# Expert weight loads from two queues, with written-out expert loops on ScalarE and VectorE

**Profiler page.** One profiled execution on the slowest core, in us unless ns is written; L12 is line 12 of the kernel. 1 busy time (PEld: TensorE's weight loads), 2 busy tenths in 40 slices (PEclk: granted clock), 3 DMA queues, 4 the chain that ended last, 5 costly groups with the idle time before them and its releaser, 6 DMA issues.

```text
span 1767.7 us, 20486 instructions
## 1 busy us (share of the span) xinstructions
PE 1586.3 (90%) x7570; PEld 1300.0 (74%) x7571; DVE 1249.4 (71%) x923; ACT 972.1 (55%) x762; POOL 84.4 (5%) x66
## 2 busy tenths in 40 slices
PE   0464979997987799999899999999999999999996
PEld 0343868886876688888688788788788788788884
DVE  7997354455554444445588888888888888887885
ACT  4242344334454143443477677676776777677673
POOL 4760000000000000000000000000000000000000
PEclk9986989998989599999999999999999999999998
DMA  5027645553532155555499899899899999999990
GB/s 123 1 39 213 231 132 190 190 191 132 189 120 72 36 166 190 176 192 190 159 355 376 301 362 380 308 369 376 307 370 340 332 379 334 335 370 338 353 373 35
DMA packets 189410, 425.29 MB, mean 241 GB/s; under 512 B 15376, under 2 KB 18448, under 8 KB 189328
## 3 DMA queue, kind: packets, MB, share of 16 engines
q1 hardware_dynamic: 188640, 421.99, 68.2%
q0 software_dynamic: 720, 2.62, 0.5%
HBM read 419.08 MB, written 1.05 MB: 238 GB/s over the span
## 4 chain that ended last, share of the span: by engine, by line
PE 80%; DVE 11%; issue 4%; ACT 3%; SPq 1%; DMA 1%; DVEq 0%; POOL 0%; ACTq 0%; POOLq 0%
PE ps L1201 25%; PE ps L1203 25%; PE ps L1202 25%; PE ps L1231 2%; PE ps L1455 2%; DVE s_ring L886 1%; ACT high L532 1%; DVE s_ring L882 1%; PE ps L1534 1%; DVE low L922 1%; DVE s_work L886 1%; SPq L341 1%; DVE s_work L882 1%; DVE xn L990 1%; DVE x L992 1%
## 5 line engine op out<-in xcount | busy, mean ns | idle before, releaser
L922 DVE TENSOR_TENSOR low<-raw,high 128x2048 fp32r<-128x2048 f32 x393 | 896.2, 2290 | 359.4 <-ACT high L532 358.8
L532 ACT ACTIVATE high<-raw 128x2048 fp32r<-128x2048 f32 x393 | 752.3, 1916 | 359.1 <-PE ps L1203 337.0
L1201 PE MATMUL ps<-high,xT_hi 128*128 128x512 f32 x1376 | 549.8, 400 | 14.9 <-issue 5.7
L1203 PE MATMUL ps<-high,xT_lo 128*128 128x512 f32 x1376 | 540.8, 393 | 0.0
L1202 PE MATMUL ps<-low,xT_hi 128*128 128x512 f32 x1376 | 540.6, 393 | 0.0
L1201 PEld LDWEIGHTS ps<-high,xT_hi 128*128 128x128 f32 x1376 | 261.6, 190 | 71.5 <-issue 7.9
L1203 PEld LDWEIGHTS ps<-high,xT_lo 128*128 128x128 f32 x1376 | 261.3, 190 | 55.7
L1202 PEld LDWEIGHTS ps<-low,xT_hi 128*128 128x128 f32 x1376 | 261.8, 190 | 54.0 <-issue 1.4
L1201 PE MATMUL ps<-high,hidT_hi 128*128 128x512 f32 x592 | 233.0, 394 | 3.7 <-DVE hidT_lo L940 3.7
L1203 PE MATMUL ps<-high,hidT_lo 128*128 128x512 f32 x592 | 231.2, 391 | 0.0
L1202 PE MATMUL ps<-low,hidT_hi 128*128 128x512 f32 x592 | 231.2, 391 | 0.0
(11 more groups left out here) (275 smaller groups left out, 901.3 us busy)
## 6 DMA issues: line engine op xcount, KB each, us to landing
raw<-in_moe_w SPq DMA_DIRECT2D x336, 1024.0 KB, 5.7
raw<-in_ffn_w SPq DMA_DIRECT2D x31, 1024.0 KB, 5.1
raw<-in_s_w_glu SPq DMA_DIRECT2D x8, 1024.0 KB, 10.2
raw<-in_w_kv SPq DMA_DIRECT2D x8, 1024.0 KB, 5.0
raw<-in_w_q SPq DMA_DIRECT2D x4, 1024.0 KB, 5.1
raw<-in_w_o SPq DMA_DIRECT2D x4, 1024.0 KB, 5.1
raw<-in_ffn_w SPq DMA_DIRECT2D x4, 512.0 KB, 4.5
gain_a<-in_norms POOLq DMA_DIRECT2D x3, 512.0 KB, 4.1
```

Of the source, the lines that this page charges most:

```text
L532: nc.scalar.activation(high[:, n % SPLIT, :], raw[:, n % RING, :], ACT.Copy)\
L922: TT(low[:, n % SPLIT, :], raw[:, n % RING, :], high[:, n % SPLIT, :].bitcast(F32), ALU.subtract)\
L1201: mm(out, left[0], right[0], start=first, stop=False)
L1203: return mm(out, left[1], right[0], start=False, stop=last)
```

**Starting point.**

| What | Value |
|---|---|
| median of 3 runs | 1766.04 us (1766.01 to 1766.48) |
| profiled execution: its own time, its span | 1769.45 us, 1767.7 us |
| TensorE busy | 1586.3 us, 90% of the span |
| VectorE busy | 1249.4 us, 71% |
| ScalarE busy | 972.1 us, 55% |
| load queue q1: data, share of the 16 DMA engines | 421.99 MB, 68.2% |
| chain that ended last: TensorE, VectorE, issue, ScalarE | 80%, 11%, 4%, 3% |

**Reference program.**

```python
def expert_block(args):
    xb, e = args
    return jnp.dot(jax.nn.silu(jnp.dot(xb, w1[e])) * jnp.dot(xb, w3[e]), w2[e])
# w1, w3: (8, 1024, 3584), w2: (8, 3584, 1024), float32
...
logits = jnp.dot(t, w_router).astype(jnp.float32) + b_router.astype(jnp.float32)
top_v, top_e = lax.top_k(logits, MOE_TOPK)      # MOE_TOPK = 2
top_w = jax.nn.softmax(top_v, axis=-1)
```

**Modification.** SyncE now issues all loads of the first nine pieces of expert 0 and after them every even piece of each expert (counted from 0); the other odd pieces are issued by ScalarE, right after its cast of the piece six places earlier, with the same wait on `low_ready` before each. The loops over experts on ScalarE and VectorE become Python loops, so that their code is written out seven times; those of SyncE (from expert 1 on) and TensorE stay hardware loops.

```diff
+        def expert_load(eng, i, c):
+            kind, j, k = ORDER[c]
+            n = MOE0 + c
+            w = a[f"moe_{kind}"][0, i:i + 1] if isinstance(i, int) else a[f"moe_{kind}"][0, bass.ds(i, 1)]
+            ...
+            eng.wait_ge(sem("low_ready"), i * PER_EXPERT + n - RING + 1)
+            eng.dma_start(piece(raw[:, n % RING, :], n, kind == "w2"),
+                          src.rearrange("o (k p) n -> p (o k) n", p=P)).then_inc(landed[n % RING], 16)
...
-            with sp.Fori(0, E) as i:
-                for c, (kind, j, k) in enumerate(ORDER):
-                    ...
+            for c in range(PER_EXPERT):
+                if c % 2 == 0 or c < SPLIT + RING - 1:
+                    expert_load(sp, 0, c)
+            with sp.Fori(1, E) as i:
+                for c in range(0, PER_EXPERT, 2):
+                    expert_load(sp, i, c)
...
+            def make_high_and_load(n, i, last=False):
+                make_high(n, i)
+                c = n - MOE0 + RING - 1
+                if c % 2 and c < PER_EXPERT:
+                    expert_load(act, i, c)
+                elif c % 2 and not last:
+                    expert_load(act, i + 1, c - PER_EXPERT)
...
-                swiglu(i * STEPS + FFN_STEPS, i, expert_pieces(make_high, i, SPLIT), ORDER, MOE0, UNITS, blocks,
+                swiglu(i * STEPS + FFN_STEPS, i, expert_pieces(make_high_and_load, i, SPLIT), ORDER, MOE0, UNITS, blocks,
...
-                walk = expert_pieces(make_high, i, FIRST_UP + SPLIT - 2)
+                walk = expert_pieces(make_last if last else make_high_and_load, i, FIRST_UP + SPLIT - 2)
...
-            with act.Fori(0, E - 1) as i:
+            for i in range(E - 1):
...
-            with dve.Fori(0, E - 1) as i:
+            for i in range(E - 1):
```

More of the change, by code:

```diff
@@ L307, in expert_pieces @@
             return Splitter(make, MOE0 + at, MOE0 + PER_EXPERT + SPLIT, i)
+        def expert_load(eng, i, c):
+            kind, j, k = ORDER[c]
+            n = MOE0 + c
+            w = a[f"moe_{kind}"][0, i:i + 1] if isinstance(i, int) else a[f"moe_{kind}"][0, bass.ds(i, 1)]
+            if kind == "w2":
+                at = j * BK + k * 2 * P
+                src = w[:, at:at + 2 * P, :]
+            else:
+                src = w[:, 4 * k * P:4 * (k + 1) * P, j * BK:(j + 1) * BK]
+            eng.wait_ge(sem("low_ready"), i * PER_EXPERT + n - RING + 1)
+            eng.dma_start(piece(raw[:, n % RING, :], n, kind == "w2"),
+                          src.rearrange("o (k p) n -> p (o k) n", p=P)).then_inc(landed[n % RING], 16)
         block = ctx.enter_context(nc.Block())
@@ L535, in _, with make_last @@
             pieces = Splitter(make_high, 0, MOE0 + SPLIT)
+            def make_high_and_load(n, i, last=False):
[5 more added lines that the diff above has]
+                    expert_load(act, i + 1, c - PER_EXPERT)
+            def make_last(n, i):
+                make_high_and_load(n, i, last=True)
             def high_of_xT(name):
```

**Forecast.** The prediction took TensorE to set the pace in the experts. From 1766 us it took 1 us for shorter waits and added 2 us for misses on ScalarE, about 1767 us, with a range of 1762 to 1796 us.

**Effect.** The kernel needs nearly the same time, 0.21% more.

| | before | after |
|---|---|---|
| median | 1766.03 us (20 runs, 1762.93 to 1769.05) | 1768.05 us (20 runs, 1765.89 to 1774.52) |
| ratio after / before | | 1.0021, 95% interval 1.0013 to 1.0029 |
| profiled execution: its own time, its span | 1769.45 us, 1767.7 us | 1771.13 us, 1769.4 us |

The kernel became slower by about 0.2%, and its times spread wider: the slowest run lies 8.6 us above the fastest, against 6.1 us before. The ratio is larger than that of the two medians (1.0011), because the slower runs lean to the long side: the means are 1765.92 us and 1769.38 us, 3.5 us apart.

What follows compares the result with a forecast made beforehand.

Steps and rivals of the forecast that it cites:

- What TensorE's bound leaves to win: In the experts: TensorE is busy 119.76 of 120 us, so only its own idle time could be won; about 1 us expected.
- loads don't bind: Load queue in the experts: 695 of 890 us spent waiting for free slots, so a second queue only fills a full ring.
- its waits for VectorE's hidden tiles: TensorE in the 890 us stretch: waits of 5.3 and 2.7 us; halving them would win 4 us, about 1 expected.
- The load issues on ScalarE: After every second cast on ScalarE: one issue, at most 0.69 us, just fits 0.80 us of idle time.
- this term of 2 us: Load issues on ScalarE: an allowance of 2 us added to the time for occasional misses.
- The step that failed: TensorE in the experts: its own program, with one 5.7 us gap ahead of a matmul, is left alone by the change.
- The strongest way to the other side: Written-out code on ScalarE or VectorE: first entry stalls each of seven passes, 7 x 4.5 = 31 us, ending near 1798 us.

**Why the prediction came out as it did.**

**What TensorE's bound leaves to win.** The prediction said that TensorE is busy for all but 0.24 us of 120 us in the experts, that loads don't bind, and that about 1 us of its waits for VectorE's hidden tiles could be won. That was right, and the size too (its stretch was the best one: in those beside it TensorE idles for 0.7 us). Where the changed kernel runs without long jumps of TensorE (below), the wait for `hidT_lo`, 1.2 us in five passes, is gone, that for `late` grew from 2.4 to 2.7 us, and a pass over an expert takes 126.1 us instead of 126.3 us. With only the loops written out the pass is 126.1 us as well, so the gain is theirs. The second load queue wins nothing: the first already spent 695 us of 890 us waiting for free slots.

**The load issues on ScalarE.** The prediction bounded one issue by 0.69 us, found that it just fits the 0.80 us of idle time between two casts, and allowed 2 us for misses. An issue takes 0.37 us, as this timeline of ScalarE in the changed kernel shows, and the next cast still starts after the same 0.80 us that end with TensorE:

```profile
1304.00 1.92 ACT L540 ACTIVATE high<-raw 128x2048 fp32r<-128x2048 f32 x1 [0.80 <-PE ps L1224]
1306.72 1.92 ACT L540 ACTIVATE high<-raw 128x2048 fp32r<-128x2048 f32 x1 [0.80 <-PE ps L1224]
1308.28 0.37 ACTq L320 DMA_DIRECT2D raw<-in_moe_w  x1
1309.44 1.92 ACT L540 ACTIVATE high<-raw 128x2048 fp32r<-128x2048 f32 x1 [0.80 <-PE ps L1224]
```

The casts stand 2.72 us apart as before, and a pass lasts 126.1 us with the issues on ScalarE and 126.1 us with all of them left on SyncE, so there were no such misses; this term of 2 us should have been zero.

**The step that failed.** The prediction took TensorE's own program for something that the change leaves alone, and so out of the sum. Its instructions are indeed the same, but not the way they are fetched. A sign of it stood in the kernel before, in the one gap of TensorE that the prediction read and set aside:

```profile
859.56 0.79 PE L1201 MATMUL ps<-high,xT_hi 128*128 128x512 f32 x1 [5.67 <-issue]
```

Ahead of it two branches of TensorE's sequencer take 4.5 and 3.6 us, and a 16 KB transfer of code starts in each (at 852.3 and 856.8 us). The main cause of the slowdown is TensorE's jump back to the head of its loop over experts: in some executions of the changed kernel it takes 5.5 to 5.8 us instead of 0.2 us, as a block of code is fetched again, and TensorE then idles 1.0 to 1.3 us in each of five passes, 6.0 us in all. Another execution of the same kernel has no such jump in these passes, and the jumps account for the difference between the two: 636.8 against 630.7 us for the five passes, 1771.13 against 1765.28 us in all. Of 32 runs of the changed kernel 15 took over 1769.5 us, of 72 of the kernel before 2; single runs without a profile can't be sorted further. With 72 semaphore increments ahead of TensorE's program, which move its loop by 72 instructions, the profiles of both kernels have no long jump back, and with them the changed kernel took 0.9979 of the time before; the kernel before with the same shift took 0.9983. The ratio of the two is 0.9996, against 1.0021 without the shift. A shift of 256 instructions, which puts the loop at the same place within a block of 256, brought a long jump (6.2 us) and times up to 1774.4 us back (ratio 1.0009, 0.9996 to 1.0022).

**The sum.** The forecast of 1767 us lies 1 us below the measured median of 1768.05 us (2.4 us below the mean), partly by luck: the 2 us that were put down to ScalarE stand for a cost that arises in TensorE's sequencer.

**The strongest way to the other side.** The prediction feared that fresh code would stall ScalarE or VectorE once in each of seven passes, 31 us in all, to 1798 us, which the stated range to 1796 us left out. It doesn't: with all loads on SyncE and only the loops written out, the ratio was 1.0002, though 8 KB transfers of code come in every pass. The right mechanism, code that isn't there when it is needed, was looked for on the wrong engine. Where it does strike ScalarE is in the other form: with the loads on ScalarE and the hardware loops kept, ScalarE stands still for some 9 us once a pass and the kernel takes 1.0292 of the time before. So these loads on ScalarE were only cheap with the loops written out.

**What stays open.** What lets TensorE's loop settle into short jumps or keeps it fetching wasn't found. The kernel before has the same TensorE program at the same place; its one profile has no long jump, but one of its later runs took 1774.01 us, so it may have them too, more rarely. Whether the load issues or the written-out code make them more frequent isn't shown either: with the written-out code alone the ratio was 1.0002 (0.9991 to 1.0013), which hints at the issues, but the interval touches that of the whole change. All three profiles with long jumps in these passes are of kernels in which ScalarE issues loads, but there are only eight profiles, and two with such issues have none. And why the shift of 72 also shortens the part before the experts was not examined.

**What to carry to other kernels.**

Here a hardware loop of about 1715 instructions kept its code between passes in some executions and not in others, and how often depended on where it stood in its engine's program. Look at the instruction transfers inside the loop and at the duration of its branch before looking at the data. Before a second load queue is added, ask whether the first one waits for slots. And when a change of 0.2% is to be judged, put the same small shift into both kernels: here 72 increments moved each of them by as much as the change itself did.

**What the runs showed of the hardware.**

- TensorE's loop of about 1715 instructions (counted in the program) ran five passes without one instruction transfer in one execution and with two 16 KB transfers in each of five passes in another, from the same program at the same place (changed kernel, 1765.28 and 1771.13 us).
- A jump to code that has to be fetched took 3.2 to 7.4 us on TensorE's sequencer, against 0.2 us otherwise; on ScalarE the same showed as 5.3 us and 3.9 us between two instructions.
- Ahead of the experts, where TensorE's code is straight, its 16 KB transfers in the kernel before lie 249 recorded instructions apart in the median.
- 72 semaphore increments in TensorE's idle first 40 us made both kernels faster by 0.2% (0.9979 and 0.9983), though they do no work; 256 of them did not (1.0009).
